# Eight-core decoder block with expert rows: a table of weight slots, and the place of the query's rotation

**Profile.** How to read it: one execution, slowest core, us unless ns; L and a number is a source line. 1 busy time by engine, 2 the same in 40 slices (tenths; PEclk the granted TensorE clock), 3 DMA queues, 4 the chain that set the end, 5 groups by cost and what they waited for, 6 DMA issues and landing times.

```text
span 343.8 us, 4590 instructions; the slowest of 8 cores (336.6 to 343.8 us)
## 1 busy us (share of the span) xinstructions
PE 267.1 (78%) x1602; PEld 129.7 (38%) x1602; DVE 185.2 (54%) x718; ACT 53.1 (15%) x107; POOL 73.9 (22%) x95
## 2 busy tenths in 40 slices
PE   5998999799999876759695796677576566865764
PEld 4997544589446554113132231222111111211211
DVE  0233699491431484687556864797543343444351
ACT  3131013013420432030004000030000000000012
POOL 1000035000040044223222242324242224234000
PEclk9998999899999996587889787878988978689868
DMA  7999999999799999999999999999999999999950
GB/s 163 302 337 298 343 335 327 342 333 327 226 315 322 348 349 318 341 328 342 339 334 330 322 329 334 342 332 344 338 333 337 341 333 318 336 332 341 331 203 31
DMA packets 15862, 108.09 MB, mean 314 GB/s; under 512 B 1760, under 2 KB 2144, under 8 KB 3296
## 3 DMA queue, kind: packets, MB, share of 16 engines
q0 software_dynamic: 9360, 67.11, 57.8%
q1 hardware_dynamic: 6480, 40.69, 36.6%
HBM read 107.53 MB, written 0.26 MB: 314 GB/s over the span
## 4 chain that ended last, share of the span: by engine, by line
DMA 45%; PE 30%; DVE 17%; issue 2%; POOL 2%; SPq 2%; ACT 1%; DVEq 0%; ACTq 0%
DMA rows<-table,idx 39%; PE psum L619 7%; DVE cacc L873 6%; DMA wring<-weights 6%; PE psum L404 5%; DVE rows L1110 5%; PE psum L494 4%; PE psum L419 3%; PE psum L392 3%; PE psum L610 2%; POOL rows L785 2%; PE psum L483 2%; DVE picked L1048 1%; PE psum L516 1%; SPq L336 1%
## 5 line engine op out<-in xcount | busy, mean ns | idle before, releaser
L1110 DVE SCALAR_TENSOR_TENSOR rows<-rows,psum 128x1024 f32<-128x1024 f32 x64 | 78.1, 1221 | 67.5 <-DMA rows<-table,idx 62.6
L610 PE MATMUL psum<-hsplit,sel 64*128 64x512 f32 x256 | 53.8, 509 | 58.2 <-DVEq L809 58.1
L785 POOL DMA_INDIRECT rows<-table,idx x63 | 59.2, 940 | 154.7 <-PE psum L619 126.2
L619 PE MATMUL psum<-rows,wide_w 128*32 128x512 f32 x512 | 86.0, 804 | 0.0
L610 PEld LDWEIGHTS psum<-hsplit,sel 64*128 64x128 f32 x256 | 22.9, 218 | 106.6 <-DVEq L809 99.5
L735 ACT ACTIVATE ge<-dots 128x2 f32<-128x2 f32 (+1 forms) x33 | 6.7, 203 | 168.1 <-DVE rows L1110 167.9
L619 PEld LDWEIGHTS psum<-rows,wide_w 128*32 128x32 f32 x512 | 16.0, 129 | 43.3 <-issue 34.1
L873 DVE SCALAR_TENSOR_TENSOR cacc<-cpad,prm,cacc 128x64 f32<-128x64 f32 x120 | 30.2, 332 | 0.1
L392 PE MATMUL psum<-xT,wring 128*128 128x96 f32 (+1 forms) x160 | 20.0, 290 | 1.6 <-DMA wring<-weights 1.6
L392 PEld LDWEIGHTS psum<-xT,wring 128*128 128x128 f32 x160 | 20.0, 207 | 2.0 <-issue 1.8
L404 PE MATMUL psum<-wring,hT 128*64 128x512 f32 (+1 forms) x96 | 18.0, 524 | 0.0
(11 more groups left out here) (169 smaller groups left out, 221.6 us busy)
## 6 DMA issues: line engine op xcount, KB each, us to landing
wring<-weights SPq DMA_DIRECT2D x34, 1024.0 KB, 21.5
xr<-xw SPq DMA_DIRECT2D x4, 512.0 KB, 16.6
keyT<-keys SPq DMA_DIRECT2D x1, 1024.0 KB, 14.4
rows<-table,idx POOLq DMA_INDIRECT x63, 18.5
rwp<-rowp SPq DMA_DIRECT2D x1, 768.0 KB, 29.9
cs<-rope SPq DMA_DIRECT2D x1, 512.0 KB, 27.1
out<-x SPq DMA_DIRECT2D x1, 256.0 KB, 2.0
cst<-consts SPq DMA_DIRECT2D x1, 165.0 KB, 12.5
```

The costliest lines, as they stand in the source:

```text
L610: mm = pe.matmul(psum[:, BANK["BC", g][half], :], sel[tok, g % NT, :], hsplit[tok, part, :], start=(part == 0), stop=(part == 1))
L619: mm = pe.matmul(psum[q * 32:(q + 1) * 32, ACC, :], wide_w[:, g % Z_SLOTS, th, NT - 1 - n:NT - 1 - n + T // 2], rows[:, slot, 1, half * HD ...
L785: pool.indirect_dma_start(rows[:, g % G_SLOTS, :, :].rearrange("p a d -> p (a d)"), None, table, bass.IndirectOffsetOnAxis(idx[:, g // SNT ...
L1110: dve.scalar_tensor_tensor(u, u, 1.0, psum[:, b:b + 2, :].rearrange("p b d -> p (b d)"), ALU.mult, ALU.mult, accum_out=dots[:, g:g + 1]).t ...
```

**Starting point.**

| what | value |
|---|---|
| median of 3 runs | 339.29 us (338.5, 339.29, 344.24) |
| profiled execution, its span on the slowest core | 343.8 us; the time nearest to it is 344.24 us |
| spans of the 8 cores in it | 336.6 to 343.8 us |
| busy: PE, DVE, ACT, POOL | 78%, 54%, 15%, 22% of the span |
| moved by DMA | 108.09 MB: 67.11 MB gathered rows, 40.69 MB plain transfers |

**Task.**

```
h = rms_norm(x, rms_mix_g);  q, k, v, g_ret, u_val, u_gate, gate_a, gate_b = split(h @ w_in)
a = (silu(g_ret) * group_norm(chunkwise_retention(rotary(q), rotary(k) / 8, v))) @ w_ret_proj
b = silu(layer_norm(causal_conv31(u_val * sigmoid(u_gate)) + dw_b)) @ w_conv_proj + b_conv_proj
x = x + (sigmoid(gate_a) * a + sigmoid(gate_b) * b) @ w_out
hn = rms_norm(x, rms_ffn_g)
scores = (hn @ w_query) . sub_keys                 # 8 heads, 2 halves, 128 keys each
experts, gates = top 16 of the sums of two top 16  # 128 experts for each token
x = x + sum_k gelu(hn . u[experts_k]) * gates_k * v[experts_k]
out = rms_norm(x, g_final)
```

**Patch.** The ring is replaced by 14 slots at places of their own. Ten are those of before; four more lie where other arrays are dead by then (16 and 24 KB: `xT`; 32 KB: `kraw` and `krot`; 0 KB: part of `xr`). A table, `LOAD_SLOT`, says which slot each load takes, and `SLOT_OPEN` which job a first load into a new slot waits for. Loads 16 and 17 (`GB` 2 and 3) go to slots 10 and 11 after `GR`; loads 22 and 23 (`WO` 0 and 1) then take the old slots 6 and 7, whose `GR` weights are used up; loads 24 and 25 (`WO` 2 and 3) take slots 12 and 13 after `SC` and `G`. On VectorE the rotation of the query stands after three taps; taps 3 to 19 follow it.

```diff
-LOAD_SLOT, LOAD_AFTER, LOAD_NTH = [], [], []
-for _i, _load in enumerate(LOADS):
-    _last = [max((i for i in range(_i) if LOAD_SLOT[i] == w), default=None) for w in range(W_SLOTS if JOB_AT[_load] < JOB_AT["PB", 0] else LATE_SLOTS)]
-    _w = min(range(len(_last)), key=lambda w: -1 if _last[w] is None else JOB_AT[LOADS[_last[w]]])
-    LOAD_AFTER.append(_last[_w])
-    LOAD_NTH.append(LOAD_SLOT.count(_w) + 1)
-    LOAD_SLOT.append(_w)
+SLOT_KB = [64 + 8 * w for w in range(W_SLOTS)] + [16, 24, 32, 0]
+SLOT_OPEN = {10: ("GR", 0), 11: ("GR", 0), 12: ("SC", 1), 13: ("G", 3)}
+LOAD_SLOT = [0, 1, 2, 3, 4, 5, 6, 7, 8, 9, 0, 1, 2, 3, 4, 5, 10, 11, 8, 9, 0, 1, 6, 7, 12, 13, 2, 3, 4, 5, 0, 1, 6, 7]
+LOAD_AFTER, LOAD_NTH = [], []
+for _i, _w in enumerate(LOAD_SLOT):
+    _same = [i for i in range(_i) if LOAD_SLOT[i] == _w]
+    LOAD_AFTER.append(LOADS[_same[-1]] if _same else SLOT_OPEN.get(_w))
+    LOAD_NTH.append(len(_same) + 1)
...
         def load(i):
             if LOAD_AFTER[i] is not None:
-                done(sp, LOADS[LOAD_AFTER[i]])
-            sp.dma_start(wring[:, LOAD_SLOT[i], :], weights[i]).then_inc(w_in[LOAD_SLOT[i]], 16)
+                done(sp, LOAD_AFTER[i])
+            sp.dma_start(wslot[LOAD_SLOT[i]][:, :], weights[i]).then_inc(w_in[LOAD_SLOT[i]], 16)
...
-        for k in range(20):
+        for k in range(3):
             tap(k)
 
         dve.wait_ge(rope_in, 16)
...
         for j in range(2):
             dve.tensor_tensor(qz[:, j, :, :], bc(qrot[:, j, :], 1, H), bc(C("hmask"), 2, T), ALU.mult).then_inc(qz_done, 1)
 
+        for k in range(3, 20):
+            tap(k)
```

More of the change, by code:

```diff
@@ L188, in build @@
     cs = at("cs", [P, 2, SEQ], 60)
-    wring = at("wring", [P, W_SLOTS, 2 * DC * P], 64)
+    wslot = [at(f"wslot{w}", [P, 2 * DC * P], kb) for w, kb in enumerate(SLOT_KB)]
     at_kb = 64 + 8 * LATE_SLOTS
@@ L294, in build @@
     x_in = [sem(f"x_in{i}") for i in range(WT)]
-    w_in = [sem(f"w_in{i}") for i in range(W_SLOTS)]
+    w_in = [sem(f"w_in{i}") for i in range(len(SLOT_KB))]
     row_in = [sem(f"row_in{i}") for i in range(G_SLOTS)]
@@ L325, in w_slot @@
     def w_slot(load, n):
-        return wring[:, LOAD_SLOT[load], :].rearrange("p (c m) -> p c m", c=n)
+        return wslot[LOAD_SLOT[load]][:, :].rearrange("p (c m) -> p c m", c=n)
     block = ctx.enter_context(nc.Block())
```

**After the run.** Faster: a run takes 0.57% less time than it did.

| | median | runs |
|---|---|---|
| before | 341.58 us (338.5 to 344.24) | 20 |
| after | 339.31 us (337.97 to 349.94) | 20 |
| ratio | 0.9943, 95% interval 0.9923 to 0.9964 | |

The change makes the kernel faster by 0.57%, or 1.9 us of 341.6 (1.2 to 2.6 by the interval), well inside 2%. Ratios, and the mean spans given further down, leave out slow runs, in which the cores of one die show a lower granted clock and take longer; 349.94 us is one of two such runs of after. The median of 339.29 us from which the prediction started came from three of these runs of before; all 20 give 341.58. The profiled execution after took 339.77 us, and its cores span 334.5 to 338.0 us.

The account below looks back on a forecast made before the run. The prediction took the DMA engines to bound the kernel nearly from end to end. It summed 339.3 us, less 3.2 for their idle stretch, plus 0.2 for losses at the edges, to about 336.3 us, range 333.8 to 338.6.

Parts of the forecast that it names:

- the hole: From 80 to 100 us, DMA engines at share 0.89 and 281 GB/s while SyncE waits for RO; closing it saves 3.2 us.
- no new hole opens: Keys still wait for PA but come while plenty is outstanding, so no new idle DMA stretch was expected; no size given.
- the edges: An allowance of 0.2 us added back to the forecast time for what gets lost at the edges.
- the first term of the sum: The time before the change, 339.3 us, from which the forecast started.
- this alone would give little: Earlier query without the closed DMA gap: little gain, since gathers share full DMA engines with the last weights.
- TensorE gains 2.2 us, and no other long wait follows: TensorE loses its 2.2 us query wait, has no other long one before the indices; first gather from 124.0 to about 121.8 us.
- The other side: Idle time shifts to the gathers' start, or earlier weights slow and TensorE's path grows 2 us: about 341 us; no separate chance.

**Why the prediction was right in its direction, and why its size and its range were off.**

**The main cause.** The kernel is faster by 1.9 us (ratio 0.9943) because the DMA engines no longer run dry between 80 and 100 us on the cores that are late. Before, that stretch had DMA shares of 0.80 and 0.89 on the two slowest cores; after, it has 0.98 to 1.01 on all eight. That transfers set the end was shown directly: the changed kernel with one weight load of 1 MB less, its last, was faster by 3.3 us (3.1 in the mean of the cores, give or take 0.6), and 1.05 MB takes 3.1 us at 337 GB/s; its first gather came no earlier. And where the query was early and one load was held back, so that the hole was there again while TensorE still reached the first gather 2.2 us sooner than before, the ratio was 0.9978 (0.9951 to 1.0005). What the runs leave open is the exact price of a hole: the parts of the change, each of which closes it, measured between 0.9915 and 0.996.

**Right: what bounds the kernel, and that the hole is closed.** The prediction said that full DMA engines bound the kernel, that SyncE's wait for RO, the last job of the retention, made them run dry, and that no new hole opens. That wait was 25.7 us on the slowest core and is 4.3 us; the slowest core after has a share of 1.00 from 80 to 100 us and 1.00 from 260 to 300 us, in the gathers.

**Wrong in size: the hole was taken as 3.2 us.** This is the term that was mis-sized. The prediction took 3.2 us off the time, less 0.2 for the edges; 1.9 us were gained. The 3.2 us were read from the slowest core of an execution that was the slowest of the 20 of before (344.24 us against a median of 341.58). By share, that core missed 2.2 us, the worst one 4.0, and the mean of the eight was 1.1 us; five cores had almost no hole. The 3.2 us came from the moved bytes of that one core; by bytes the mean of the eight missed 1.6 us. The gain of 1.9 us lies between the mean and the worst core. A likely reason, argued and not shown, is that the time is that of the slowest core and the hole sits on cores that are late already. It fits a second chip, on which the spans of all cores are known for both kernels: the mean of the cores fell by 0.4 us and the slowest core by 1.7 us (342.7 to 341.1 us in the mean over the runs), so most of the gain there is the slowest core coming nearer to the others.

**Wrong: the range, by its base.** It ended at 338.6 us, and 339.31 was measured. What put the time outside is the first term of the sum more than the hole. The start of the sum, 339.29 us, was the median of three runs, two of which lay at the low end of what 20 runs then showed (338.5 to 344.24, median 341.58). The measured ratio on 339.29 would be 337.4 us, inside the range. Its width answered for the change and not for the base; three runs that spread over 5.7 us were a sign of that.

**Wrong: "this alone would give little", said of the early query.** With the rotation of the query moved and the weight slots left as before, the ratio was 0.9915 (0.988 to 0.995), a gain no smaller than that of both parts. The prediction followed the 2.2 us along TensorE to the first gather, where indeed they don't count: TensorE waited for its weights instead, and with load 22, the one that SyncE had stood before, held back to about its old time the same early query gave 0.9978 (0.9951 to 1.0005). What it missed is that RO lies on the same path, and RO's end lets SyncE issue load 22. RO ended up to 3.9 us earlier, counted from the start of the job K, and this closed the hole without the table of slots. The table alone gave 0.996 (0.9924 to 0.9996) and also closed it. Either part is enough; together they gave 0.995 (0.9926 to 0.9974) beside these, not the product. In the mean of the cores the early query alone was even 0.7 us shorter than both together, which no run here explains.

**Half right: TensorE gains 2.2 us, and no other long wait follows.** SC, the retention's first job, which had waited 1.9 to 2.2 us for the query, doesn't wait any more. But on six of eight cores its matmuls also ran slow before. These are stretches of 2 us on core 7 before, around the wait for the query (us; busy PE, PEld, DVE, ACT, POOL; clock, DMA share, GB/s):

```profile
60.00:62.00 2.00, 0.99 (x6) 0.10 (x2) 1.93 (x12) 0.60 (x1) 0.00 (x0) 1.00 1.04 353
62.00:64.00 2.00, 0.86 (x3) 0.76 (x4) 1.05 (x4) 0.00 (x0) 0.00 (x0) 0.94 0.99 347
64.00:66.00 2.00, 2.00 (x6) 1.61 (x5) 0.00 (x0) 0.00 (x0) 0.00 (x0) 0.50 1.06 352
66.00:68.00 2.00, 2.00 (x8) 1.63 (x8) 0.88 (x2) 0.00 (x0) 0.00 (x0) 0.71 0.95 315
68.00:70.00 2.00, 2.00 (x11) 1.68 (x10) 1.26 (x4) 0.00 (x0) 0.00 (x0) 1.00 0.99 328
```

The granted clock falls to 0.50 behind the wait, and SC takes 5.41 us; after, SC takes 3.65 us. The Trainium skill, "TensorE: Matmul & The Clock Gate", section "What's actually happening", knows two levels, 1.2 GHz after idling and 2.4 GHz once busy; these rows agree, with 0.50 and 1.00, and 0.94 and 0.71 where a stretch holds both. So the wait and the slow matmuls together cost 2.2 + 1.8 us on such a core, close to the 3.9 us by which RO moved. The wait alone doesn't bring the slow matmuls: with the query late and the table in place it stands at 2.1 us on all eight cores, and only one of them has a clock of 0.50 and a slow SC. Without the wait no core of six traces has a slow SC (its last matmul starts 3.3 to 3.4 us behind its first, on the slow cores 5.0 to 5.1). What decides between the two was not found. Of this lead TensorE lost part again to waits for weights, 3.7 us on the slowest core after, where the slowest core of before had none behind the query's wait: at the first gather 2.5 us were left in the mean of the cores, for the 2.2 that were forecast.

**The other side** (a new hole at the first gathers, about 341 us) didn't come: the share from 120 to 140 us is 0.99 on the slowest core after, as before.

**What to carry to other kernels.**

Where transfers bound a kernel, ask for each engine's work not only what waits for its result but which transfer may be issued at its end: here TensorE's head start was worth nothing clear at the gathers, and its gain came by one issue of SyncE. Two changes that close the same hole don't add up, so look for a shared target before summing. When the time is that of the slowest of eight cores, size a hole from the table of all cores and from more than one execution, and give the base a share in the range.

**What the runs showed of the hardware that was not expected.**

A hole in one core's transfers is partly used by another core. With one load held back until the job GB 2, which opened a hole on all cores, core 2 moved 387 GB/s from 88 to 92 us while core 3 moved 16, and core 4 moved 373 while core 5 moved 63; from 140 to 300 us of before, with all cores streaming, each moves 332 to 335. This fits the holes' price in that kernel, 4.7 us more of missing DMA time in the mean of the cores than with the load held for less long and 3.3 us more span, but it was not shown to be the reason. The Trainium skill, "HBM Reference", section "Specifications (TRN2)", has two cores share one memory's bandwidth, about 358 GB/s each when both stream and about 425 alone. The rows agree in direction, with 332 to 335 and 387, but not in every window: in the next 4 us core 2 moved 424 while core 3 moved 324. Each core's windows count from its own first instruction, and the traces don't say how far these lie apart, so such windows need not be the same microseconds. Which cores are pairs can be read from the trace of before, where only cores 0, 5 and 7 have a large hole: between 86 and 92 us cores 1, 4 and 6 reach 406 to 426 GB/s in stretches of 2 us, and cores 2 and 3, without a hole, no more than 344. That fits pairs 0 and 1, 2 and 3, 4 and 5, 6 and 7.

A DMA share near 1.00 does not fix the rate. Before, cores 2 and 3 show shares of 0.99 and 1.00 from 80 to 100 us with 307 GB/s, where the changed kernel moves 322 to 338. Why the rate is lower just there was not settled.
